# First layer's attention: the second softmax map joined to the first on GpSimd, one transpose per head, row weights applied on the way out

### What does this kernel compute?

```python
def diff_attention(q, k, v, lam):              # q, k: 8 heads, 2 maps, width 32; v: width 64
    ...
        s = jnp.einsum('bhmqd,bhmkd->bhmqk', qi, k).astype(jnp.float32) * scale
        s = jnp.where(kpos[None, :] <= qpos[:, None], s, -jnp.inf)
        p = jax.nn.softmax(s, axis=-1)
        pd = p[:, :, 0] - lam * p[:, :, 1]
        return jnp.einsum('bhqk,bhkd->bhqd', pd.astype(v.dtype), v)

def memory_attention(q, mem_n, w_kv, qnorm, knorm):
    ...
    p = jax.nn.softmax(s, axis=-1)
    return jnp.einsum('bhsm,bmhd->bshd', p.astype(v.dtype), v).reshape(Bz, S, M_WIDTH)
```

### What does the change do?

For merged units VectorE now makes one ratio for a row, factor times first sum over second sum, and keeps the first map's inverse sum in a tile of row weights. GpSimd multiplies the second map by the ratio and adds it to the first, both in place in SBUF. TensorE transposes one map in place of two; the row weights are applied when the values leave PSUM. Memory units transpose their two unweighted maps and need GpSimd no more; their way out gets a second VectorE operation. The turn comes three units behind the scores and the values four, and the exponentials have four buffers.

```diff
@@ -890,18 +890,19 @@
     nc = kit.nc
     U = len(units)
     with ExitStack() as st:
-        probs = kit.sb(st, "probs", [P, 3, 2, 512])
+        probs = kit.sb(st, "probs", [P, 4, 2, 512])
         probs_turned = kit.sb(st, "probs_turned", [P, 2, 2, 512])
         least = kit.sb(st, "least_scores", [P, 4, 2])
         sums = kit.sb(st, "prob_sums", [P, 4, 2])
         inv = kit.sb(st, "inverse_sums", [P, 4, 2])
-        weights = kit.sb(st, "prob_weights", [P, 4, 2])
-        diagonal = kit.sb(st, "weights_on_diagonal", [P, 3, 2, P])
+        ratio = kit.sb(st, "map_ratios", [P, 4])
+        row_weights = kit.sb(st, "row_weights", [P, len(finishes), 8])
         scored = kit.counter("scored", U)
         least_ready = kit.counter("least_ready", U)
         exp_ready = kit.counter("exp_ready", U)
-        weights_ready = kit.counter("weights_ready", U)
-        weighted = kit.counter("probs_weighted", U)
+        merged_until = [sum(x["merged"] for x in units[:u]) for u in range(U + 1)]
+        weights_ready = kit.counter("weights_ready", merged_until[U])
+        weighted = kit.counter("probs_weighted", merged_until[U])
         turned = kit.counter("probs_turned", U)
 
         def parts(u):
@@ -931,15 +932,17 @@
                 ins.then_inc(scored.sem, 1)
 
             def turn_probs(u):
-                pe.wait_ge(weighted.sem, weighted(u + 1))
+                merged = units[u]["merged"]
+                if merged:
+                    pe.wait_ge(weighted.sem, weighted(merged_until[u + 1]))
+                else:
+                    pe.wait_ge(exp_ready.sem, exp_ready(u + 1))
                 for side in parts(u):
                     if kept_until(side, u - 1):
                         pe.wait_ge(kept[side].sem, kept[side](kept_until(side, u - 1)))
-                merged = units[u]["merged"]
                 for a in range(0, units[u]["n"], P):
-                    for m in range(2):
-                        out = kit.ps[:, 4 + (u % 2 if merged else m), a:a + P]
-                        ins = nc.tensor.matmul(out, probs[:, u % 3, m, a:a + P], diagonal[:, u % 3, m, :], start=(m == 0 or not merged), stop=(m == 1 or not merged))
+                    for m in range(1 if merged else 2):
+                        ins = nc.tensor.transpose(kit.ps[:, 4 + (u % 2 if merged else m), a:a + P], probs[:, u % 4, m, a:a + P], kit.ident)
                 ins.then_inc(turned.sem, 1)
 
             def sum_values(u):
@@ -957,13 +960,13 @@
                         ins = nc.tensor.matmul(values_bank(g)[:, at:at + 64], probs_turned[:, u % 2, side, s * P:(s + 1) * P], v, start=(s == 0), stop=(s == len(vs) - 1))
                 ins.then_inc(summed.sem, 1)
 
-            for i in range(U + 3):
+            for i in range(U + 4):
                 if i < U:
                     scores(i)
-                if 2 <= i <= U + 1:
-                    turn_probs(i - 2)
-                if i >= 3:
-                    sum_values(i - 3)
+                if 3 <= i <= U + 2:
+                    turn_probs(i - 3)
+                if i >= 4:
+                    sum_values(i - 4)
 
         def vector(dve):
             step = kit.dve_step
@@ -978,13 +981,14 @@
 
             def weigh(u):
                 dve.wait_ge(exp_ready.sem, exp_ready(u + 1))
-                step(dve, nc.vector.reciprocal(inv[:, u % 4, :], sums[:, u % 4, :]))
-                factor = units[u]["factor"]
-                if factor is None:
-                    ins = nc.vector.tensor_copy(weights[:, u % 4, :], inv[:, u % 4, :])
+                at = units[u]["weights_at"]
+                by_row = row_weights[:, units[u]["group"], at:at + 1]
+                if units[u]["merged"]:
+                    step(dve, nc.vector.reciprocal(inv[:, u % 4, :], sums[:, u % 4, :]))
+                    nc.vector.tensor_copy(by_row, inv[:, u % 4, 0:1])
+                    nc.vector.scalar_tensor_tensor(ratio[:, u % 4:u % 4 + 1], sums[:, u % 4, 0:1], units[u]["factor"], inv[:, u % 4, 1:2], ALU.mult, ALU.mult).then_inc(weights_ready.sem, 1)
                 else:
-                    ins = nc.vector.tensor_tensor(weights[:, u % 4, :], inv[:, u % 4, :], factor, ALU.mult)
-                ins.then_inc(weights_ready.sem, 1)
+                    step(dve, nc.vector.reciprocal(row_weights[:, units[u]["group"], at:at + 2], sums[:, u % 4, :]))
 
             def keep_first(u):
                 if 0 not in parts(u):
@@ -997,31 +1001,31 @@
 
             def finish(g):
                 dve.wait_ge(summed.sem, summed(last_of[g] + 1))
-                finishes[g](dve, values_bank(g)).then_inc(finished.sem, 1)
-
-            for i in range(U + 4):
+                finishes[g](dve, values_bank(g), row_weights[:, g, :]).then_inc(finished.sem, 1)
+
+            for i in range(U + 5):
                 if i < U:
                     row_least(i)
                 if 1 <= i <= U:
                     weigh(i - 1)
-                if 2 <= i <= U + 1:
-                    keep_first(i - 2)
-                if i >= 4 and last_of[units[i - 4]["group"]] == i - 4:
-                    finish(units[i - 4]["group"])
+                if 3 <= i <= U + 2:
+                    keep_first(i - 3)
+                if i >= 5 and last_of[units[i - 5]["group"]] == i - 5:
+                    finish(units[i - 5]["group"])
 
         def scalar(act):
-            for i in range(U + 2):
+            for i in range(U + 3):
                 if i < U:
                     n = units[i]["n"]
                     act.wait_ge(least_ready.sem, least_ready(i + 1))
-                    if i >= 3:
-                        act.wait_ge(turned.sem, turned(i - 2))
+                    if i >= 4:
+                        act.wait_ge(turned.sem, turned(i - 3))
                     for m in range(2):
-                        ins = nc.scalar.activation(probs[:, i % 3, m, 0:n], kit.ps[:, 2 * (i % 2) + m, 0:n], ACT.Exp, scale=-1.0,
+                        ins = nc.scalar.activation(probs[:, i % 4, m, 0:n], kit.ps[:, 2 * (i % 2) + m, 0:n], ACT.Exp, scale=-1.0,
                                                    bias=least[:, i % 4, m:m + 1], accum_out=sums[:, i % 4, m:m + 1])
                     ins.then_inc(exp_ready.sem, 1)
-                if i >= 2 and 1 in parts(i - 2):
-                    u = i - 2
+                if i >= 3 and 1 in parts(i - 3):
+                    u = i - 3
                     n = units[u]["n"]
                     act.wait_ge(turned.sem, turned(u + 1))
                     if u >= 2:
@@ -1030,11 +1034,12 @@
 
         def gpsimd(pool):
             for u in range(U):
-                pool.wait_ge(weights_ready.sem, weights_ready(u + 1))
-                if u >= 3:
-                    pool.wait_ge(turned.sem, turned(u - 2))
-                nc.gpsimd.tensor_tensor(diagonal[:, u % 3, :, :], kit.ident.unsqueeze(1).broadcast_to([P, 2, P]),
-                                        weights[:, u % 4, :].unsqueeze(2).broadcast_to([P, 2, P]), ALU.mult).then_inc(weighted.sem, 1)
+                if units[u]["merged"]:
+                    n = units[u]["n"]
+                    first, second = probs[:, u % 4, 0, 0:n], probs[:, u % 4, 1, 0:n]
+                    pool.wait_ge(weights_ready.sem, weights_ready(merged_until[u + 1]))
+                    kit.pool_step(pool, nc.gpsimd.tensor_scalar(second, second, ratio[:, u % 4:u % 4 + 1], None, ALU.mult))
+                    nc.gpsimd.tensor_tensor(first, first, second, ALU.add).then_inc(weighted.sem, 1)
 
         elementwise(kit, vector=vector, scalar=scalar, gpsimd=gpsimd, tensor=tensor)
 
@@ -1333,7 +1338,7 @@
         for f in range(2):
             maps = [(mq_turned[64 * r:64 * r + 64, f, t * P:(t + 1) * P], mk_turned[64 * r:64 * r + 64, f, :]) for r in range(2)]
             values = [[mem_v[:, m, 256 + h * 64:256 + (h + 1) * 64] for m in range(TM)] for h in (2 * f, 2 * f + 1)]
-            units.append(dict(maps=maps, n=MEM, causal=False, merged=False, values=values, at=(128 * f, 128 * f + 64), group=group0 + t, factor=None))
+            units.append(dict(maps=maps, n=MEM, causal=False, merged=False, values=values, at=(128 * f, 128 * f + 64), group=group0 + t, weights_at=2 * f))
     return units
 
 
@@ -1784,6 +1789,10 @@
             elementwise(kit, vector=vector, scalar=scalar, tensor=tensor, sync=sync)
 
 
+        def weighted_heads(dst, psum, w):
+            H = w.shape[1]
+            return nc.vector.tensor_tensor(heads(dst, 64), heads(psum, 64), w.unsqueeze(2).broadcast_to([P, H, 64]), ALU.mult)
+
         units, finishes = [], []
         for group, t in enumerate(reversed(range(TX))):
             for h in range(8):
@@ -1792,11 +1801,16 @@
                     b = 32 * (c % 4)
                     maps.append((qT[b:b + 32, c // 4, t * P:(t + 1) * P], kT[b:b + 32, c // 4, :]))
                 values = [y[:, s, BV + h * 64:BV + (h + 1) * 64] for s in range(t + 1)]
```

(11 more changed lines are left out.)

### Where does the old version spend its time?

The page is one execution under the profiler, slowest core; times in us unless marked ns, Lnnn a source line. Parts: engine busy times, 40 slices in busy tenths (PEclk is TensorE's granted clock), DMA queues, the critical chain, the costliest instruction groups (busy, mean ns, idle before and its releaser), DMA issues. The chain is left out here.

```text
span 3143.3 us, 42897 instructions
## 1 busy us (share of the span) xinstructions
PE 2878.8 (92%) x18239; PEld 1669.4 (53%) x18239; DVE 1176.7 (37%) x2249; ACT 672.4 (21%) x1532; POOL 295.2 (9%) x383
## 2 busy tenths in 40 slices
PE   6999998999898899998999979799999699999998
PEld 3344574446576465557898833565444444444443
DVE  1052461096344169834656665441012311111111
ACT  2111341101233155413333214331001100000000
POOL 0000020000001000002666400100000000000000
PEclk9999999998897999999999999899999799999999
DMA  8431003142000321001011142104210399999998
GB/s 270 160 134 54 1 35 120 41 99 64 1 1 34 130 90 46 35 12 45 30 37 33 33 149 87 48 1 179 96 60 21 134 427 426 427 426 427 427 426 361
DMA packets 136560, 442.23 MB, mean 141 GB/s; under 512 B 29634, under 2 KB 41350, under 8 KB 108589
## 3 DMA queue, kind: packets, MB, share of 16 engines
q1 hardware_dynamic: 136370, 439.48, 36.3%
HBM read 428.70 MB, written 10.76 MB: 140 GB/s over the span
## 5 line engine op out<-in xcount | busy, mean ns | idle before, releaser
L333 PE MATMUL banks<-weight_ring,rows_turned 128*128 128x512 f32 (+1 forms) x1576 | 680.3, 592 | 30.9 <-DMA weight_ring<-in_w_in 14.7
L333 PEld LDWEIGHTS banks<-weight_ring,rows_turned 128*128 128x128 f32 x1576 | 300.2, 196 | 403.7 <-issue 390.1
L2410 PE MATMUL banks<-rows_turned,weight_ring 128*128 128x256 f32 (+1 forms) x768 | 252.8, 489 | 1.6 <-PEq L1363 1.3
L2410 PEld LDWEIGHTS banks<-rows_turned,weight_ring 128*128 128x128 f32 x768 | 147.1, 192 | 100.5 <-issue 85.7
L3936 PE MATMUL banks<-weight_ring,chosen_turned 128*64 128x512 f32 (+1 forms) x696 | 174.5, 558 | 10.3 <-DMA weight_ring<-in_w_up 6.6
L3936 PE MATMUL banks<-expert_weights_early,chosen_turned 128*64 128x512 f32 (+1 forms) x672 | 169.3, 558 | 11.6 <-DMA expert_weights_early<-in_w_up 8.0
L1431 PE MATMUL banks<-weight_ring,mix_turned 128*128 128x512 f32 x320 | 138.8, 594 | 4.2 <-DMA weight_ring<-in_l_w_out 2.5
L4038 DVE TENSOR_TENSOR hidden<-hidden,banks 128x512 f32<-128x512 f32 (+1 forms) x24 | 14.0, 639 | 325.6 <-PE banks L3936 325.6
L333 PE MATMUL banks<-weight_ring,branch_turned 128*128 128x512 f32 x256 | 112.8, 594 | 1.9 <-PE banks L333 1.2
L3936 PEld LDWEIGHTS banks<-weight_ring,chosen_turned 128*64 128x64 f32 x696 | 62.3, 137 | 97.8 <-issue 94.0
L3936 PEld LDWEIGHTS banks<-expert_weights_early,chosen_turned 128*64 128x64 f32 x672 | 60.8, 137 | 95.3 <-issue 91.7
(11 more groups left out here) (541 smaller groups left out, 4489.2 us busy)
## 6 DMA issues: line engine op xcount, KB each, us to landing
weight_ring<-in_w_gate SPq DMA_DIRECT2D x29, 1408.0 KB, 17.2
weight_ring<-in_w_up SPq DMA_DIRECT2D x29, 1408.0 KB, 15.1
expert_weights_early<-in_w_gate SPq DMA_DIRECT2D x28, 1408.0 KB, 19.0
expert_weights_early<-in_w_up SPq DMA_DIRECT2D x28, 1408.0 KB, 16.4
expert_weights_early<-in_w_down SPq DMA_DIRECT2D x36, 1024.0 KB, 17.0
weight_ring<-in_w_down SPq DMA_DIRECT2D x35, 1024.0 KB, 17.6
weight_ring<-in_l_w_in SPq DMA_DIRECT2D x15, 2048.0 KB, 8.4
weight_ring<-in_w_in SPq DMA_DIRECT2D x13, 2048.0 KB, 7.8
```

The lines of the kernel that those rows point to most:

```text
L333: ins = kit.nc.tensor.matmul(self.bank(u), lhsT, rhs, start=(k == 0), stop=(k == nk - 1))
L2410: ins = nc.tensor.matmul(kit.ps[:, bank(u), 0:n], w[:, k, f * P:(f + 1) * P], hT[:, k, h0:h0 + n], start=(k == 0), stop=(k == KD - 1))
```

### How fast was the old version?

| | before |
|---|---|
| time, median of 3 runs | 3143.83 us (3138.04 to 3144.28) |
| the profiled execution: its span | 3143.3 us |
| busy PE / DVE / ACT / POOL, whole program | 2878.8 / 1176.7 / 672.4 / 295.2 us |
| first layer's attention, stretch | about 346 to 457 us |
| busy in 346 to 460 us: PE / PEld / DVE / ACT / POOL | 106.54 / 85.90 / 71.34 / 54.43 / 24.42 us |

### What happened to the run time?

Change in run time: +0.64%.

The changed kernel takes 3161.91 us (median of 4 runs, 3160.97 to 3165.12) against 3143.54 us (4 runs, 3138.04 to 3144.28): ratio 1.0064, 95% interval 1.0051 to 1.0076 (estimated from the single runs; the quotient of the medians is 1.0058). The forecast was 3130 us.

The account below looks back on a forecast made before the run. TensorE was taken to bound the first layer's attention; savings of 7.5, 5, 2 and perhaps 1 us by key count made about 15 us, taken as 13 for new waits. Predicted 3130 us, between 3124 and 3139.

Parts of the forecast that it names:

- half of the turn: First layer's attention, 32 merged units: turn halved, about 0.94 us off each 512-key unit, period 2.95 us, 8 units saving 7.5 us.
- 15 us in all: Attention savings summed: 7.5 us (512 keys), 5 (384), 2 (256), perhaps 1 (128), memory units about none; 13 taken for new waits.
- a clock of 0.97 over the stage: First layer's attention: TensorE busy 106.54 of 114 us at granted clock 0.97, read as TensorE bounding it.
- a unit with 384 keys: Attention, 384 keys: 0.7 us off some 3.4 us per unit, saving 5 us, TensorE busy 26.90 of 27 us.
- the stretch read as 256 keys: Attention, 256 keys: VectorE, busy 13.29 of 18 us, comes close to its limit; 2 us saved of 3.7 us.
- Two passes over 512 columns: GpSimd in the attention: two passes over a map take about 2.4 us, below the 2.95 us period, so expected hidden.
- strongest way to the other side: GpSimd's per-row-scalar multiply at 4 us sets a period of about 5.2 us; attention grows some 25 us, 3169 us; slower 0.05.
- the 2.95 us on which the forecast's gain rests: Attention: period left for a 512-key unit once the halved turn takes about 0.94 us from 3.88 us.
- TensorE bounds the stage: First layer's attention, about 111 us: TensorE goes through turn, values and scores without a pause, 1.89, 0.93 and 1.06 us.
- The deeper order: Attention: the turn waits one unit longer, so GpSimd's two passes are expected to be hidden.
- the longer VectorE chain: Attention, 256 keys: one small VectorE operation more in each unit brings VectorE, busy 13.29 of 18 us, close to its limit.
- a difference in this stage reaches the end whole: First layer's attention: nothing removed lies under a transfer, DMA share 0.01, so the gain should reach the end nearly whole.

### Why was the prediction wrong?

**The main cause.** The change takes work from TensorE, and with it the work that had raised TensorE's clock; nearly the whole attention runs at 1.2 in place of 2.4 GHz. The granted clock over the attention is 0.52 of full after and was 0.97 before, a unit with 512 keys takes 4.66 us in place of 3.88, and the attention ends 16.2 us later, the whole difference of the spans. Two runs show it from both sides. The changed kernel with its turns made by matmuls, and twice over, so that TensorE has the work of before and all else is the change, took 3145.67 us (ratio to before 1.0007, interval 0.9996 to 1.0018) with the clock at 1.00. The kernel before with half of its turn left out, and no other part of the change, took 3178.82 us at the median, ratio 1.0084 (1.0051 to 1.0117): seven of its ten runs took 3173 to 3184 us, at a lower mean clock over the program (0.939 to 0.942) than the other three (0.949 to 0.953).

**The step that failed.** The forecast took half of the turn (the step in which TensorE transposes the exponentials), 0.94 us, off a period of 3.88 us for a unit with 512 keys, which left 2.95 us. In like manner it found 15 us in all and took 13, for 3130 us. It priced every term at the clock of before, and the clock was itself a product of the work that was to go. TensorE's terms were sound where the clock held: with half of the turn left out of the kernel before, a unit took 2.99 us in the stretch at full clock. At the low clock the changed unit's terms are 2.01 us for the scores, 0.91 for the turn and 1.74 for the values, 4.66 us. That is more than the 3.88 us at the full clock, and TensorE is busy without a pause all the same.

**What the profile before showed of it.** The clock fell to 0.50 at 349 us, in a wait of 3.25 us, and rose to 1.00 at 356 us, at the end of the 16 matmul instructions of the first turn. The forecast saw a clock of 0.97 over the stage and did not ask what had brought it back. The Trainium skill, in TensorE: Matmul & The Clock Gate, Part 1, says that the throttled clock is the default and that activity releases it. The trace agrees as to direction, 0.50 from the wait on and 1.00 from the end of the dense turn; but full busy time goes with either clock here: in the changed kernel TensorE was busy 30.00 of 30 us at 0.50.

**What the clock does not hang on.** Not on the wait at the start alone: with discarded matmuls there, in the changed kernel, the clock stayed at 1.00 over it, then fell to 0.50 by 362 us, and the kernel took 3155.67 us. Nor on the turn being transposes: with matmuls in their place the clock stayed at 0.50 for 120 us (3180.82 us), and with every transpose made twice four of eight runs took 3137 to 3146 us, and the profiled one of them shows the clock at 1.00 from 390 us. The Trainium skill, in TensorE: Matmul & The Clock Gate, Part 4, says that the full clock does not engage for transposes. These two runs do not bear that out as the cause here: without a transpose the clock stayed low, and with twice as many it could rise. What made the difference in these runs was how much TensorE had to do in a unit: with twice the matmuls in the turn the clock was at 1.00, and so it was, until about 420 us, with the transposes as they are and the scores made over all 128 rows in place of 32 (3137.86 us; such scores add up four maps and are not the reference's). In the last run the clock did not fall at the start, so it shows the clock held and not raised; and whether the scores' rows or their longer time (1.94 us in place of 1.13) held it stays open. So does the general question of which part of TensorE's work counts.

**The turn was mis-sized, without harm.** The forecast halved it. A transpose is one instruction where the float32 matmul was two, so 16 became 4, and even at half the clock the turn took 0.91 us, about the 0.95 us expected. It also left TensorE less to do than the forecast thought. Two readings were off and changed little: a unit with 384 keys takes 3.2 us before, not some 3.4 (eight from 375.30 to 400.83 us by their scores), and the stretch read as 256 keys, 412 to 430 us, has the scores of units with 128 keys from 419.64 us on.

**GpSimd was mis-sized, without effect at this clock.** Two passes over 512 columns were put at 2.4 us by a two-input pass of 1.18 us. The multiply by a per-row scalar took 1.57 us and the addition 1.27 us, 2.84 us. In 4.66 us they are hidden. The forecast's strongest way to the other side, a multiply of 4 us, did not come about. Its price was too high as well: a period of 5.2 us in place of 3.88 us costs 8 units with 512 keys 10.6 us. With the passes scaled by the keys, the units with 384 and 256 keys, 3.2 and 2.35 us each by the starts of their scores before, add some 8 us, so an estimate from these rows is 18 us and not 25. At the full clock they were the limit where a run showed it: 3.03 us from multiply to multiply, back to back, with the scores made over all rows. That is 0.08 us above the 2.95 us on which the forecast's gain rests; no run has the changed kernel as it is at the full clock. GpSimd's groups in the changed kernel (count, busy us, mean ns):

```profile
L1041 POOL TENSOR_SCALAR probs<-probs,map_ratios 128x512 f32<-128x512 f32 x8 | 12.5, 1565 | 355.6 <-DVE map_ratios L989 355.4
...
L1042 POOL TENSOR_TENSOR probs<-probs 128x512 f32<-128x512 f32 x8 | 10.1, 1265 | 0.7
```

**What held.** TensorE bounds the stage as it ran. The deeper order and the longer VectorE chain cost nothing that can be seen: with both, and TensorE's work of before, the ratio was 1.0007. And a difference in this stage reaches the end whole: it ends 16.2 us later, and so does the program.

### What carries over to other kernels?

Before taking work off a TensorE that sets the pace, look for the places where its granted clock rose and at what it did just before; if the change removes that work, price the stage at both clock levels and ask whether the new stream at half the clock still beats the old one at the full clock. A fully busy TensorE does not prove the full clock, so read the clock beside the busy share in every stretch. Where a leaner stream is wanted all the same, it pays only if the clock can be held: here the lean kernel at half the clock cost 18 us, and the one with heavier scores (which are not the reference's), at the full clock for most of the stage, was 6 us faster than before at the median.

### What did the runs show of the hardware?

- One and the same program can get either clock: the kernel before with half of its turn left out gave seven runs at 3173 to 3184 us (mean clock 0.939 to 0.942) and three at 3144 to 3153 us (0.949 to 0.953). The changed kernel with its turns by matmuls kept within 4 us (0.939 to 0.942), and with these matmuls made twice within 13 us (0.955 to 0.959).
- Leaving work out can be dearer than doing it: making the turn's matmuls twice in place of once took 35 us off the changed kernel, 3180.82 to 3145.67 us.
- GpSimd's multiply by a per-row scalar is slower than its addition of two tiles: 1565 against 1265 ns for 128x512 elements.
- Matmul instructions on different 32-row strips run two at a time: the four float32 score instructions of a unit, over 512 columns, take 1.13 us when its two maps lie on different strips, and 1.94 us, one after another, when each takes all 128 rows, both at the full clock.
